# Encoder layer on one core: earlier key transposes and score maximum in the projection, router product in four column quarters in the mixing stage

## What was changed

In the projection stage the transposes of the previous tile's keys, and ScalarE's copy of them, come before the uv product instead of after it. VectorE finds the maximum of the attention scores before the layer norm instead of after it, and the layer norm is two instructions instead of three. In the mixing stage the router weights become the stationary operand, padded from 16 to 32 columns; the eight products go to four quarters of the array's columns, two to a quarter, with the transposed tile as the moving operand (128 columns). The four partial results, one per 32 partitions, are copied to SBUF by ScalarE and added by one more product with a matrix that GpSimd builds from the identity, and which also turns them back to tokens by experts. This last product stands behind the transposes of the next tile.

```diff
-            hi_sb lo_sb uv_sq inner0 inner g_exp g_exp1 g_rec guv bn_a bn_b var_eps rstd_v vn vn_g vln_sb sp_ps ob_sb
+            hi_sb lo_sb uv_sq inner0 inner g_exp g_exp1 g_rec guv bn_a bn_b var_eps rstd_v vn vln_sb sp_ps ob_sb
...
                         nc.scalar.activation(qc[:], ps_a[:, 0:D_C], ACT.Copy).then_inc(s["qc_sb"], 1)
+                        if not is_first(t):
+                            out_k(t - 1)
                         if more:
                             square_x(t + 1, 1 - u, n)
                         act.wait_ge(s["z_uv"], t + 1)
                         ge(act, s["guv"], t)
                         nc.scalar.activation(uv_a[:], ps_b[:], ACT.Square).then_inc(s["uv_sq"], 1)
-                        if not is_first(t):
-                            out_k(t - 1)
...
                         rotate(ps_c[:], qkv[:, 0, :], u, s["rotq_a"], s["rotq"])
-                        dve.wait_ge(s["rstd_v"], t + 1)
-                        ge(dve, s["sp_ps"], t)
-                        nc.vector.tensor_scalar(vln[:], uv_b[:, D_B:], mv[:, 0:1], rsv, ALU.subtract, ALU.mult).then_inc(s["vn"], 1)
-                        dve.wait_ge(s["vn"], t + 1)
-                        nc.vector.tensor_tensor(vln[:], vln[:], ln_g[:], ALU.mult).then_inc(s["vn_g"], 1)
-                        dve.wait_ge(s["vn_g"], t + 1)
-                        nc.vector.tensor_tensor(vln[:], vln[:], ln_b[:], ALU.add).then_inc(s["vln_sb"], 1)
-
                         dve.wait_ge(s["sc_ps"], t + 1)
                         nc.vector.tensor_reduce(mx, ps_s[:], AX_X, ALU.max).then_inc(s["maxed"], 1)
                         dve.wait_ge(s["maxed"], t + 1)
                         ge(dve, s["p_sb"], t)
                         nc.vector.tensor_scalar(nmx, mx, -SCALE, None, ALU.mult).then_inc(s["nmx_sb"], 1)
+
+                        ge(dve, s["sp_ps"], t)
+                        nc.vector.scalar_tensor_tensor(out=vln[:], in0=uv_b[:, D_B:], scalar=mv[:, 0:1], in1=ln_g[:],
+                                                       op0=ALU.subtract, op1=ALU.mult).then_inc(s["vn"], 1)
+                        dve.wait_ge(s["vn"], t + 1)
+                        dve.wait_ge(s["rstd_v"], t + 1)
+                        nc.vector.scalar_tensor_tensor(out=vln[:], in0=vln[:], scalar=rsv, in1=ln_b[:],
+                                                       op0=ALU.mult, op1=ALU.add).then_inc(s["vln_sb"], 1)
...
                         product(ps_a, u, 3 * D_A + 2 * D_B, D_C).then_inc(s["z_qc"], 1)
+                        if not is_first(t):
+                            turn_k(t - 1)
                         ge(pe, s["v_sb"], t)
                         product(ps_b, u, 3 * D_A, 2 * D_B).then_inc(s["z_uv"], 1)
-                        if not is_first(t):
-                            turn_k(t - 1)
...
-        w_r = ph.sb("w_r", [P, KC, NE])
+        w_r = ph.sb("w_r", [P, KC, LANE])
+        parts = ph.sb("parts", [P, P])
+        fold = ph.sb("fold", [P, NE])
...
+        ps_g = ph.psum("ps_g", [P, 512])
...
+                sp.wait_ge(s["padded"], 1)
+                sp.dma_start(w_r[:, :, 0:NE], A["w_router"].rearrange("(k p) e -> p k e", p=P)).then_inc(consts, 16)
...
+                nc.gpsimd.memset(w_r[:, :, NE:], 0.0).then_inc(s["padded"], 1)
...
+                def fold_lanes():
+
+                    lane = [ident[:, g * LANE:g * LANE + NE] for g in range(P // LANE)]
+                    pool.wait_ge(consts, 48)
+                    nc.gpsimd.tensor_tensor(fold[:], lane[0], lane[1], ALU.add).then_inc(s["fold_a"], 1)
+                    pool.wait_ge(s["fold_a"], 1)
+                    nc.gpsimd.tensor_tensor(fold[:], fold[:], lane[2], ALU.add).then_inc(s["fold_b"], 1)
+                    pool.wait_ge(s["fold_b"], 1)
+                    nc.gpsimd.tensor_tensor(fold[:], fold[:], lane[3], ALU.add).then_inc(s["fold_set"], 1)
...
                 def out_n(t):
                     act.wait_ge(s["nT_ps"], t + 1)
+                    ge(act, s["parts_ps"], t)
+                    nc.scalar.activation(xnT[:], ps_n[:], ACT.Copy).then_inc(s["nT_sb"], 1)
+
+                def out_parts(t):
+                    act.wait_ge(s["parts_ps"], t + 1)
                     ge(act, s["r_ps"], t)
-                    nc.scalar.activation(xnT[:], ps_n[:], ACT.Copy).then_inc(s["nT_sb"], 1)
+                    nc.scalar.activation(parts[:], ps_g[:, 0:P], ACT.Copy).then_inc(s["parts_sb"], 1)
...
                             out_n(t - 2)
+                            out_parts(t - 2)
...
                 def route(t):
+
                     pe.wait_ge(s["nT_sb"], t + 1)
+                    ge(pe, s["parts_sb"], t)
+                    lanes = P // LANE
+                    for n in range(KC // lanes):
+                        for g in range(lanes):
+                            k = n * lanes + g
+                            x_ = nc.tensor.matmul(ps_g[g * LANE:(g + 1) * LANE, 0:P], w_r[:, k, :], xnT[:, k, :], start=(n == 0),
+                                                  stop=(n == KC // lanes - 1))
+                    x_.then_inc(s["parts_ps"], 1)
+
+                def gather(t):
+                    pe.wait_ge(s["fold_set"], 1)
+                    pe.wait_ge(s["parts_sb"], t + 1)
                     ge(pe, s["rexp_sb"], t)
-                    for k in range(KC):
-                        x_ = nc.tensor.matmul(ps_r[:, 0:NE], xnT[:, k, :], w_r[:, k, :], start=(k == 0), stop=(k == KC - 1))
-                    x_.then_inc(s["r_ps"], 1)
+                    nc.tensor.matmul(ps_r[:, 0:NE], parts[:], fold[:], start=True, stop=True).then_inc(s["r_ps"], 1)
...
                             route(t - 2)
                         if not (last and u):
                             turn(t + 1, 1 - u)
+                        if not first:
+                            gather(t - 2)
                         product(t, u, 1)
...
                 route(NT - 2)
                 turn_n(NT - 1, 1)
+                gather(NT - 2)
                 route(NT - 1)
+                gather(NT - 1)
```

More of the change, by code:

```diff
@@ L353, in body @@
                         pool.wait_ge(s["var_eps"], t + 1)
-                        ge(pool, s["vn"], t)
+                        ge(pool, s["vln_sb"], t)
                         nc.gpsimd.tensor_tensor(rsv, vev, half[:, 0:1], ALU.pow).then_inc(s["rstd_v"], 1)
@@ L1009, in mix_phase @@
 def mix_phase(nc, A, affinity, w_out):
+    LANE = 32
     with Phase(nc, "mix") as ph:
@@ L1038, in mix_phase @@
         ps_r = ph.psum("ps_r", [P, 512])
-        names = """topped shifted weighted wden_sb tot_sb rtot_sb wfin_sb scaled3 added_a added_b sq_a ms_a rs_a
+        ps_g = ph.psum("ps_g", [P, 512])
+        names = """padded fold_a fold_b fold_set parts_ps parts_sb topped shifted weighted wden_sb tot_sb rtot_sb wfin_sb scaled3 added_a added_b sq_a ms_a rs_a
             oa_out cT_ps hi_sb lo_sb y_a y_b x1_a x1_b sq_y ms_y rs_y xn_sb nT_ps nT_sb r_ps rmax_sb rneg_sb
@@ L1096, in _ @@
                 sp.dma_start(g_ffn[:], A["g_ffn"]).then_inc(consts, 16)
-                sp.dma_start(w_r[:], A["w_router"].rearrange("(k p) e -> p k e", p=P)).then_inc(consts, 16)
+                sp.wait_ge(s["padded"], 1)
+                sp.dma_start(w_r[:, :, 0:NE], A["w_router"].rearrange("(k p) e -> p k e", p=P)).then_inc(consts, 16)
                 load_o(2, 0)
@@ L1140, in _ @@
                 join(1, 1)
+                fold_lanes()
                 loop(pool, body)
@@ L1205, in _ @@
                     out_n(t)
+                    out_parts(t)
                     softmax(t)
```

## What the kernel has to compute

```python
def encoder(x, mem, ...):
    h = rmsnorm(x, g_mix[l])
    z = h @ w_in[l]
    q_a = rope(z[..., :D_A]...); k_a = rope(z[..., D_A:2 * D_A]...)
    v_a = z[..., 2 * D_A:3 * D_A]
    uv_b = z[..., 3 * D_A:3 * D_A + 2 * D_B]
    q_c = z[..., 3 * D_A + 2 * D_B:]
    o_a = dilated_attention(q_a, k_a, v_a)
    o_b = spatial_gating(uv_b, ln_b_g[l], ln_b_b[l], w_spatial[l], b_spatial[l])
    o_c = memory_attention(q_c, mem, g_mem[l], w_mem_kv[l])
    o = concatenate([rmsnorm(o_a, ...), rmsnorm(o_b, ...), rmsnorm(o_c, ...)])
    x = x + o @ w_out[l]
    x = x + expert_choice(rmsnorm(x, g_ffn[l]), w_router[l], w_gate[l], w_up[l], w_down[l])
# in spatial_gating: v = layernorm(gelu(v), ln_g, ln_b), then a product with w_s
# in expert_choice: aff = softmax(xt @ w_router), 1024 x 16 weights
```

## Where the time went without the edit

| | us |
|---|---|
| median of 3 runs (3502.82 to 3510.45) | 3509.1 |
| profiled execution, its own time | 3511.34 |
| its span | 3509.6 |
| TensorE busy (94% of the span) | 3293.9 |
| VectorE busy (47%) | 1660.1 |
| ScalarE busy (40%) | 1417.9 |
| TensorE busy from 88 to 860 us (projection stage), of 772.00 | 758.18 |
| TensorE busy from 1390 to 1706 us (mixing stage), of 316.00 | 314.17 |

### Profiler output for the unedited kernel

One profiled execution on the slowest core, in us unless ns is written; L12 is line 12 of the kernel. 1 busy time (PEld: TensorE's weight loads), 2 busy tenths in 40 slices (PEclk: granted clock), 3 DMA queues, 4 the chain that ended last, 5 costly groups with the idle time before them and its releaser, 6 DMA issues. The chain is left out here.

```text
span 3509.6 us, 56486 instructions
## 1 busy us (share of the span) xinstructions
PE 3293.9 (94%) x21902; PEld 2990.7 (85%) x21902; DVE 1660.1 (47%) x3601; ACT 1417.9 (40%) x2992; POOL 532.6 (15%) x478
## 2 busy tenths in 40 slices
PE   4999999998999996999659999999999999999997
PEld 2888888886777775888449999999999999999997
DVE  3544554553667775555463333333333333333454
ACT  4333333332788883333123333333333333333443
POOL 0111111111411112222010011110011111011232
PEclk8999999999999998999769999999999999999999
DMA  5111111112754444555324555554455554455685
GB/s 201 38 57 53 47 49 56 50 46 78 228 165 117 125 114 145 182 182 181 108 91 128 157 160 157 157 157 128 149 157 157 157 157 136 142 166 157 203 276 199
DMA packets 336509, 474.66 MB, mean 135 GB/s; under 512 B 22832, under 2 KB 250032, under 8 KB 336176
## 3 DMA queue, kind: packets, MB, share of 16 engines
q1 hardware_dynamic: 317728, 403.79, 35.9%
q0 software_dynamic: 18576, 68.03, 7.0%
HBM read 360.33 MB, written 111.41 MB: 134 GB/s over the span
## 5 line engine op out<-in xcount | busy, mean ns | idle before, releaser
L1894 DVE TENSOR_TENSOR warm_lo<-warm_stage,warm_hi 128x2048 fp32r<-128x2048 f32 x192 | 440.0, 2292 | 624.5 <-ACT warm_hi L1400 623.5
L1400 ACT ACTIVATE warm_hi<-warm_stage 128x2048 fp32r<-128x2048 f32 x192 | 366.6, 1909 | 3.7 <-DMA warm_stage<-in_w_gate 2.6
L2000 PE MATMUL exp_ps_g<-exp_xT_hi,warm_lo 128*128 128x384 f32 x1024 | 345.9, 338 | 1.7 <-DVE exp_xT_lo L1901 1.7
L2000 PE MATMUL exp_ps_u<-exp_xT_hi,warm_lo 128*128 128x384 f32 x1024 | 345.9, 338 | 0.0
L2000 PE MATMUL exp_ps_u<-exp_xT_lo,warm_hi 128*128 128x384 f32 x1024 | 345.9, 338 | 0.0
L2000 PE MATMUL exp_ps_g<-exp_xT_lo,warm_hi 128*128 128x384 f32 x1024 | 345.9, 338 | 0.0
L2000 PE MATMUL exp_ps_u<-exp_xT_hi,warm_hi 128*128 128x384 f32 x1024 | 345.9, 338 | 0.0
L2000 PE MATMUL exp_ps_g<-exp_xT_hi,warm_hi 128*128 128x384 f32 x1024 | 345.9, 338 | 0.0
L936 ACT ACTIVATE att_prob<-att_prob,att_o 128x256 f32<-128x256 f32 (+1 forms) x576 | 265.8, 464 | 76.2 <-DVE att_o L980 73.2
L1778 POOL DMA_INDIRECT scratch_y<-exp_ye,route_slots x45 | 98.5, 2189 | 1188.9 <-ACT exp_ye L1868 1179.5
L1852 ACT ACTIVATE exp_hT_hi<-exp_hid 128x768 fp32r<-128x768 f32 x64 | 54.2, 847 | 427.5 <-DVE exp_hid L1915 427.5
(11 more groups left out here) (300 smaller groups left out, 7846.4 us busy)
## 6 DMA issues: line engine op xcount, KB each, us to landing
warm_stage<-in_w_gate SPq DMA_DIRECT2D x128, 512.0 KB, 4.5
warm_stage<-in_w_up SPq DMA_DIRECT2D x128, 512.0 KB, 4.5
warm_stage<-in_w_down SPq DMA_DIRECT2D x128, 512.0 KB, 4.5
mix_o<-scratch_o SPq DMA_DIRECT2D x72, 264.0 KB, 3.0
att_v<-scratch_v SPq DMA_DIRECT2D x64, 256.0 KB, 3.9
scratch_xn<-mix_xn SPq DMA_DIRECT2D x24, 520.0 KB, 3.2
prj_x<-in_x SPq DMA_DIRECT2D x24, 512.0 KB, 3.4
att_v<-scratch_v SPq DMA_DIRECT2D x192, 64.0 KB, 2.1
```

Source lines behind the costliest of these rows:

```text
L1400: self.nc.scalar.activation(self.hi[:, m % self.RW, :, :], self.stage[:, m % self.RS, :, :], ACT.Copy).then_inc(self.hi_sb, 1)
L1894: nc.vector.tensor_tensor(w_lo[:, m % RW, :, :], stage[:, m % RS, :, :], w_hi[:, m % RW, :, :].bitcast(F32), ALU.subtract).then_inc(s["w_l ...
L2000: x_ = nc.tensor.matmul(ps[:, f, 0:S], a[:, m % RW, k, f * P:(f + 1) * P], b[:, k, :], start=(n == 0), stop=(n == 3 * KC - 1))
```

## A guess before measuring

TensorE was taken to bound both changed stages. Projection 10 us net less, mixing 13 us less and the two routers at the end 2 us less summed to 25 us less, 3484 us, with a range of 3470 to 3500 us.

## Timing with the edit

Faster: a run takes 1.1% less time than it did.

| | before | after |
|---|---|---|
| median | 3508.2 us (4 runs, 3502.82 to 3510.45) | 3467.9 us (4 runs, 3462.96 to 3472.96) |
| ratio | | 0.9887, 95% interval 0.9869 to 0.9906 |
| TensorE busy | 3293.9 us | 3260.1 us |
| VectorE busy | 1660.1 us | 1631.2 us |

What follows compares the result with a forecast made beforehand.

Steps and rivals of the forecast that it cites:

- TensorE bounds both stages, so only its own stream and its waits count: Projection and mixing: only what leaves TensorE's own stream, or a wait in it, was said to change the time.
- The wait of the q product, 0.52 us a tile, 11.9 us in all, vanishes: Projection: the q product's wait for ScalarE's copy of the transposed keys should vanish, 0.52 us a tile over 23 tiles.
- One more switch from transposes to products costs 0.1 us a tile, 2 us in all: Projection: one added switch from fp32 transposes to a product should cost about 0.1 us, 2 us in all.
- VectorE's reordering and shorter layer norm are off the path: Projection: shorter layer norm and earlier score maximum should bring nothing, as no wait of TensorE ends in them.
- The router takes about 0.8 us in quarters: Mixing: router product, 1.70 us a tile before, should take 0.8 us, between 1.07 us and 0.54 us at twice the overlap.
- The adding product costs 0.3 us a tile, and ScalarE's copy hides under the transposes: Mixing: the product adding the router's parts should cost 0.3 us a tile; ScalarE's copy of them should hide under the transposes.
- 2 us less for the two tiles at the end: End of mixing: two routers may lose 1.8 us each and gain 0.8 us each of copy and adding product.
- The rival, quarters that do not overlap, 3528 us: Mixing: without overlap and with weight loads showing, router about 2.6 us, 29 us more in 24 tiles; chance of slower 0.06.

## Review

### Why the prediction was wrong: wait, switch and router mis-sized, and VectorE's part wrongly put at nothing

The prediction gave 3484 us, 25 us less; the kernel takes 3467.9 us, 40 us less. The direction was right. The failed step is the size of what leaves TensorE's stream: in the projection 10 us net were forecast and 19.5 us went, in the mixing stage 13 us and 17.3 us, behind it 2 us and 4.3 us. Besides, VectorE's part was put at nothing, and together with the earlier key transposes it is worth 14 us. The main cause of the gain is that TensorE, which bounds both stages, lost a wait in one and most of its router product in the other. In the mixing stage the router product now runs in four column quarters at once, 0.58 us a tile instead of 1.70 us; this change alone measured 21 us less (3484.2 against 3505.0 us, ratio 0.9935). In the projection the q product no longer waits for ScalarE's copy of the transposed keys, since the transposes and the copy now come before the uv product. This move (the keys' move below) alone measured only 5 to 6 us less (ratio 0.9984); with VectorE's score maximum also put ahead of its layer norm it measured 17 to 19 us less (0.9947). 0.9935 x 0.9947 = 0.9882, and the whole change measured 0.9887.

- **TensorE bounds both stages, so only its own stream and its waits count.** It held. Most of the gain is accounted for by distances between starts of TensorE's instructions, 0.77 us a tile in the projection and 0.79 us in the mixing; and with VectorE's part alone VectorE was busy 29 us less (1630.9 instead of 1660.1 us) while the time stayed the same (ratio 0.9995).
- **The wait of the q product, 0.52 us a tile, 11.9 us in all, vanishes.** It vanished, but its size was the first wrong term. From the start of the q_c transposes to that of the q product there were 0.90 us with the wait and 0.13 us without: 0.77 us a tile, 18 us over 23 tiles. The prediction took the idle time of the list of waits, which starts at the modelled end of the transposes, 0.38 us after their start, although without a wait the next instruction starts 0.13 us after them. The Trainium skill, "Perfetto Trace Analysis", section "Tensor Engine Instruction (MATMUL, LD_WEIGHTS)", says that the end of a matmul in the profile is computed and not observed; the two distances agree with that.
- **One more switch from transposes to products costs 0.1 us a tile, 2 us in all.** It cost nothing: the uv product, the keys' transposes and the way to the q_c transposes took 5.47 + 0.44 = 5.91 us before (uv product first) and 0.35 + 5.56 = 5.91 us after (transposes first). The 0.50 us of the first product instruction behind the wait, from which the 0.1 us was worked out, was a duration, and durations of overlapping instructions do not add up.
- **VectorE's reordering and shorter layer norm are off the path.** True alone: it changed nothing (0.9995, interval 0.9985 to 1.0005). False beside the keys' move, and here the reasoning failed and not only a size. Before the change ScalarE's last exponential ended 0.24 us before the transposes of the probabilities started (463.04 and 463.28 us). Taking 0.77 us out of TensorE's stream made those exponentials late: with the keys' move alone a new wait of 0.58 us a tile stood there, 14 us of the 18. Moving the 2.2 us of layer norm behind the maximum gave it all back, even with the layer norm in its three old instructions. The two-instruction layer norm in its old place gave most of it back (ratio 0.9954, with 0.20 us of wait a tile left). That the change contained this repair was luck for the prediction: without it the projection stretch shrank by only 3.9 us (772.3 to 768.4 us) and not by the 10 us forecast, and the prediction had not asked what the saved time would run into.
- **The router takes about 0.8 us in quarters.** It takes 0.58 us, with 0.09 us more before it starts. The estimate lay between two and four quarters at a time; with all eight products in one quarter the router took 1.86 us, 3.2 times as long, so more than three work at once on average. The Trainium skill, "TensorE: Matmul & The Clock Gate", section "Measured speedup vs the span model", has a measured 2.38 times for three column tiles with 512 moving columns, 0.79 of their number. The 3.2 times measured here for four tiles with 128 moving columns in fp32, 0.80 of their number, is in line with it.
- **The adding product costs 0.3 us a tile, and ScalarE's copy hides under the transposes.** It held: 0.24 us, with no wait for the copy in the loop. In sum the mixing saved 0.79 us a tile where 0.6 us was forecast, 17.3 us where 13 us was.
- **2 us less for the two tiles at the end.** The profiled executions show 4.3 us less from the last output product to the expert choice. The last router's 3.6 us became 1.4 us up to the end of the adding product (1672.40 to 1673.84 us). Part of the gain is the clock's: in the first 10 us of this stretch the granted clock was on average 0.72 of full speed (2.4 GHz) before and 1.00 after. With the router changed alone the clock was as low as before (0.69) and the stretch took 20.1 us. So by these profiles some 2.9 of the 4.3 us are the router's and 1.4 us the clock's. The split is rough, one profile of each: two kernels with the old router (the keys' move, and the keys' move with the maximum first) had 0.81 and 0.84 there and took 20.6 and 20.3 us, and the wait for a transfer at the end of the stretch varies by some tenths. What sets the clock apart stays open.
- **The rival, quarters that do not overlap, 3528 us.** It fell. With all eight products forced into one quarter the router took 1.86 us and not the 2.6 us of the rival, and the kernel 3502.0 us in one run with the rest of the change in place.

The attention stage, which the change does not touch, was 3.1 us shorter in the profiled execution after. In the six kernels made for the experiments, with the same attention code, it took from 442.9 to 453.2 us, with no order by what was changed (443.2 us with the router in one quarter, 453.2 us with the keys' move and the short layer norm). These 3 us are therefore not counted as the change's. They are part of the difference of the two profiles; whether they are part of the difference of the medians stays open.

### What to carry to other kernels

Price a wait of TensorE by the distance between the starts of the instructions around it, less the distance that the same pair shows where it does not wait; the idle time in the list of waits was a third too small here. Before a wait of x us is taken out of the bounding engine's stream, look at every later dependence of the same tile and ask whether its producer is ready x us earlier: a chain with 0.2 us to spare turned 14 of 18 us into another wait, and the cure was only to put the instruction that feeds the chain ahead of one that does not. A product with few output columns is a candidate for the column quarters of the array, even when its parts must be copied and added by one more product, as long as the copy has other work to hide under, as it had in the loop here.

### What the runs showed of the hardware

- Eight fp32 products, 128x32 stationary and 128 columns moving, take 0.58 us spread over four column quarters and 1.86 us in one; the weight load of 32 columns shows 110 ns in both cases, against 192 ns for 128 columns before the change.
- The adding product, with 16 moving columns in fp32, behind transposes of 128x128, cost 0.24 us with 128 rows of the array in use and 0.51 us with 32 rows.
- A VectorE instruction with two tensor inputs in SBUF took 1.39 to 1.40 us beside a GpSimd addition that reads SBUF, and 0.42 to 0.48 us behind it, in the three-instruction and the two-instruction form alike; the maximum, whose only input is in PSUM, took 1.21 to 1.22 us in either place. The Trainium skill, "SBUF — State Buffer", section "Who interferes with whom", says that a VectorE instruction with two SBUF inputs contends with a GpSimd instruction that reads SBUF, and that the contended port pair is an exclusive lock. The traces fit this: in one tile GpSimd's addition ran from 456.54 to 457.93 us, and the multiplication that started beside it at 456.82 us ended at 458.22 us, 0.29 us behind it.
